# A streaming encoder layer on eight cores: the opening's loads, row additions and convolution taps in another order

## The edit

The loads of tile 0's rows of x are issued behind block 0 instead of behind block 2; the five source rows move from slots 0 to 4 of the row buffer to slots 3 to 7, and only rows 4 and 0 are spread before the first projection, the others behind it. GpSimd adds row 4 to tile 0's rows ahead of its tap sums, sums 14 taps of chunk 3 instead of 18 (VectorE takes 17 instead of 13), and runs the sample's windows before the first norm. VectorE takes the taps of chunk 0 as two sums (even and odd taps, one for each of two PSUM banks), in one stretch, and adds them at the end. TensorE runs 7 taps of chunk 1 ahead of block 1, and block 1 of tile 1 ahead of tile 0's output projection; ScalarE and VectorE take the gate of that block earlier to match.

```diff
--- before.py
+++ after.py
@@ -92,7 +92,7 @@
 
 
 
-K_DVE, K_POOL = range(0, 13), range(13, KC)
+K_DVE, K_POOL = range(0, 17), range(17, KC)
 
 LATE = (8, 10, 12, 14, 16, 18, 20)
 
@@ -193,7 +193,7 @@
         diag += [mixf[:, 1024:1152]]
 
         ts = acc[:, 1, 0:8 * TS].rearrange("p (a n) -> p a n", a=8)
-        rowsrc = xrt[0:1, 0:5, :]
+        rowsrc = xrt[0:1, 3:8, :]
         onerow = lnq[0:1, 0:128]
         xrb = xrt[:].rearrange("p a n -> p (a n)").bitcast(BF16)
         ring = [wring[i][:] for i in range(NB)] + [xrb[:, 8192:12288], xrb[:, 12288:16384]]
@@ -527,27 +527,29 @@
                 mm.then_inc(s_tb.h, s_tb.tick(h))
 
         def pe_program():
-            for i in (4, 0, 1, 2):
+            for i in (4, 0):
                 pe_rows(i)
             pe_inproj_first()
             pe_inproj(0, 0, ("f", 0), (2, 3))
             pe_inproj("s", 0, ("f", 0))
-            pe_rows(3)
+            for i in (1, 2, 3):
+                pe_rows(i)
+            pe_conv_first(range(0, 7))
             pe_inproj(0, 1, ("f", 1))
             pe_inproj("s", 1, ("f", 1))
-            pe_conv_first(range(0, 6))
+            pe_conv_first(range(7, 12))
             pe_inproj(0, 2, ("f", 2))
             pe_inproj("s", 2, ("f", 2))
-            pe_conv_first(range(6, 22))
+            pe_conv_first(range(12, 22))
             pe_fold()
             pe_conv_first(range(22, KC))
             pe_inproj(1, 0, ("f", 0), (0, 1))
             pe_stats(0)
             pe_inproj(1, 0, ("f", 0), (2, 3))
+            pe_inproj(1, 1, ("f", 1))
             pe_wout(0, (0, 3), (0, 4), (0,))
             pe_stats("s")
             pe_wout(0, (0, 3), (0, 4), (1, 2, 3))
-            pe_inproj(1, 1, ("f", 1))
             pe_wout("s", (0, 3), (0, 4))
             pe_turn_rows(0, ("f", 2))
             for j in range(8):
@@ -828,13 +830,14 @@
                 act_silu(t, c)
 
         def act_program():
-            for i, f in ((4, 1.0 / ALPHA), (0, ALPHA), (1, ALPHA), (2, 1.0)):
+            for i, f in ((4, 1.0 / ALPHA), (0, ALPHA)):
                 act_row(i, f)
             act_glu(0, 0)
             act_glu(0, 1)
             act_glu("s", 0)
             act_glu("s", 1)
-            act_row(3, 1.0)
+            for i, f in ((1, ALPHA), (2, 1.0), (3, 1.0)):
+                act_row(i, f)
             act_glu(0, 2)
             act_glu(0, 3)
             act_glu("s", 2)
@@ -865,6 +868,8 @@
             act_rstd_conv(0)
             for c in range(4):
                 act_silu(0, c)
+            act_glu(1, 2)
+            act_glu(1, 3)
             for c in range(4):
                 act_prep("s", c)
             act_conv_ln("s")
@@ -883,9 +888,11 @@
                     break
                 for c in range(3):
                     act_nb(i, c)
-                act_glu(nx, 2)
+                if i > 0:
+                    act_glu(nx, 2)
                 act_nb(i, 3)
-                act_glu(nx, 3)
+                if i > 0:
+                    act_glu(nx, 3)
                 act_hT(i, 0)
                 if i > 0:
                     act_uhist(nx)
@@ -987,40 +994,46 @@
 
         def dve_tap_first(c, k):
 
+
             wk = params[:, P_CW + c * KC + k:P_CW + c * KC + k + 1]
-            o, src = C[c // 2 % 2 if c < 3 else 0], v0[:, c, k:k + TT]
-            if k == 0:
+            o, src = C[k % 2 if c == 0 else c - 2], v0[:, c, k:k + TT]
+            back = 2 if c == 0 else 1
+            if k < back:
                 dve.wait_ge(s_zero, "v")
                 dve.wait_ge(s_v, (0, c))
-                if c == 3:
+                if c > 0:
                     dve.wait_ge(s_acc, (0, 0))
-                dve.e.tensor_scalar(out=o[:], in0=src, scalar1=wk, scalar2=pcol(P_CB, c) if c < 3 else 0.0, op0=ALU.mult,
+                dve.e.tensor_scalar(out=o[:], in0=src, scalar1=wk, scalar2=pcol(P_CB, c) if c < 3 and k == 0 else 0.0, op0=ALU.mult,
                                     op1=ALU.add).then_inc(s_tap.h, s_tap.tick((0, c, k)))
-            elif k == KC - 1:
+            elif c == 2 and k == KC - 1:
                 dve.wait_ge(s_tap, (0, c, k - 1))
                 dve.e.scalar_tensor_tensor(out=acc[:, c, :], in0=src, scalar=wk, in1=o[:], op0=ALU.mult,
                                            op1=ALU.add).then_inc(s_acc.h, s_acc.tick((0, c)))
             else:
-                dve.wait_ge(s_tap, (0, c, k - 1))
-                dve.e.scalar_tensor_tensor(out=o[:], in0=src, scalar=wk, in1=o[:], op0=ALU.mult,
+                dve.wait_ge(s_tap, (0, c, k - back))
+                out = acc[:, 0, :] if c == 0 and k == KC - 2 else o[:]
+                dve.e.scalar_tensor_tensor(out=out, in0=src, scalar=wk, in1=o[:], op0=ALU.mult,
                                            op1=ALU.add).then_inc(s_tap.h, s_tap.tick((0, c, k)))
 
         def dve_taps_first():
-            for k in range(14):
+            for k in range(KC):
                 dve_tap_first(0, k)
                 yield
+            dve.wait_ge(s_tap, (0, 0, KC - 1))
+            dve.wait_ge(s_tap, (0, 0, KC - 2))
+            dve.e.tensor_tensor(out=acc[:, 0, :], in0=C[0][:], in1=acc[:, 0, :], op=ALU.add).then_inc(s_acc.h, s_acc.tick((0, 0)))
+            yield
+            done = 0
             for k in range(KC):
-                if k + 14 < KC:
-                    dve_tap_first(0, k + 14)
-                    yield
                 dve_tap_first(2, k)
                 yield
-                if 17 <= k < 17 + len(K_DVE):
-                    dve_tap_first(3, K_DVE[k - 17])
+                if (k + 1) * len(K_DVE) // (KC - 1) > done and done < len(K_DVE):
+                    dve_tap_first(3, K_DVE[done])
+                    done += 1
                     yield
             dve.wait_ge(s_tap, (0, 3, K_DVE[-1]))
             dve.wait_ge(s_pa, len(K_POOL) - 1)
-            dve.e.tensor_tensor(out=acc[:, 3, :], in0=C[0][:], in1=acc[:, 3, :], op=ALU.add).then_inc(s_acc.h, s_acc.tick((0, 3)))
+            dve.e.tensor_tensor(out=acc[:, 3, :], in0=C[1][:], in1=acc[:, 3, :], op=ALU.add).then_inc(s_acc.h, s_acc.tick((0, 3)))
 
         def step(taps, n):
             for _ in range(n):
@@ -1195,11 +1208,10 @@
             dve_glu(0, 0)
             step(taps, 5)
             dve_glu(0, 1)
-            step(taps, 9)
+            step(taps, 27)
             dve_glu(0, 2)
-            step(taps, 4)
             dve_glu(0, 3)
-            step(taps, 8)
+            step(taps, 14)
             for c in range(4):
                 dve_glu("s", c)
             step(taps, 200)
@@ -1214,6 +1226,8 @@
             for c in range(4):
                 dve_norm(0, c)
             dve_conv_sample(1)
+            dve_glu(1, 2)
+            dve_glu(1, 3)
             dve_pairs("s", 0)
             dve_pairs("s", 1)
             for i in tiles:
@@ -1242,8 +1256,9 @@
                     if i == 0 and c == 0:
                         dve_conv_ln("s")
                 dve_nmean1(i, 3)
-                dve_glu(nx, 2)
-                dve_glu(nx, 3)
+                if i > 0:
+                    dve_glu(nx, 2)
+                    dve_glu(nx, 3)
                 if i == 0:
                     dve_sums1("s", 0)
                 dve_hT(i, 1)
@@ -1502,6 +1517,8 @@
             pool_cast((0, 4))
             for k in range(10, KC):
                 pool_diag(k)
+            for c in range(4):
+                pool_x1(0, c)
             for n in range(1, len(K_POOL)):
                 pool_tap_sum(n)
             pool_window(0, 0)
@@ -1510,16 +1527,13 @@
             pool_cast((0, 6))
             pool_window(0, 2)
             pool_window(0, 3)
-            for c in range(3):
-                pool_x1(0, c)
             pool_cast((0, 7))
+            pool_windows_sample()
+            pool_x1("s", 0)
             pool_rstd1(0, 0)
-            pool_x1(0, 3)
             pool_rstd1(0, 1)
             pool_cast((0, 8))
-            pool_windows_sample()
             pool_rstd1(0, 2)
-            pool_x1("s", 0)
             pool_rstd1(0, 3)
             pool_first_pass()
             for i in tiles:
@@ -1638,14 +1652,16 @@
             sp_load(s_hv, rtmp[0][:, 4 * PH:4 * PH + 4 * CH], sc_in)
             sp_load(s_hu, rtmp[0][:, 0:4 * PH], sp_in)
             sp_load(s_rc, rcnt[:], rcnt_in)
+            sp.wait_ge(s_cast[0], ("f", 0))
+            sp.wait_ge(s_sp, (0, 1))
+            for c in range(4):
+                sp_x(0, c)
             sp.wait_ge(s_cast[1], ("f", 1))
             sp_load(s_wp, rtmp[1][:], w_pool)
             sp.wait_ge(s_cast[2], ("f", 2))
             sp.wait_ge(s_sp, (3, 1))
             for h in range(2):
                 sp_load(s_wu[h], xrt[:, 4:8, h * 512:(h + 1) * 512], wblk[3 + h].rearrange("p (a n) -> p a n", a=8)[:, 0:4, :])
-            for c in range(4):
-                sp_x(0, c)
             sp_x("s", 0)
             sp_state("s")
             for b in range(3):
```

## The computation

```python
SEQ, D_MODEL, D_FF = 8192, 1024, 4096      # one prompt of 8192 frames and one sample of 16 frames for each core
def trunk_layer(x, hist_pool, hist_conv, pos0, ...):
    z = x @ w_in + b_in                    # (B, L, 512 + 2 * 512)
    u, a, g = z[..., :512], z[..., 512:1024], z[..., 1024:]
    v = a * jax.nn.sigmoid(g)              # GLU
    u_ext = concat([hist_pool, u]); v_ext = concat([hist_conv, v])
    # pool_mixer: trailing mean over windows 2/4/8/16 minus the token, a 128x128 map for each group
    # conv_mixer: causal depthwise convolution (31 taps), LayerNorm over 512 channels, swish
    mix = concat([pool_mixer(u_ext, pos0, w_pool, pool_scale), conv_mixer(v_ext, ...)])
    h = layer_norm(DN_ALPHA * x + mix @ w_out + b_out, ln1_g, ln1_b)
    f = jnp.square(jax.nn.relu(h @ w_up)) @ w_down
    y = layer_norm(DN_ALPHA * h + f, ln2_g, ln2_b)
    return y, u_ext[:, -15:], v_ext[:, -30:]
```

## Baseline

| | |
|---|---|
| time, median of 3 runs | 2521.56 us (2511.97 to 2997.73) |
| profiled execution, its own time | 2496.29 us |
| its span, slowest core | 2495.3 us (cores 2488.6 to 2495.3) |
| granted TensorE clock, mean of a core | 0.994 to 0.996 |
| busy: PE (TensorE matmul) | 2451.4 us, 98% |
| busy: DVE (VectorE) | 1957.2 us, 78% |
| busy: ACT (ScalarE) | 1140.4 us, 46% |
| busy: POOL (GpSimd) | 1294.1 us, 52% |
| chain that ended last, by engine | PE 93%, DMA 2%, POOL 2% |

### Profiler output for the unedited kernel

The page is one execution under the profiler, slowest core; times in us unless marked ns, Lnnn a source line. Parts: engine busy times, 40 slices in busy tenths (PEclk is TensorE's granted clock), DMA queues, the critical chain, the costliest instruction groups (busy, mean ns, idle before and its releaser), DMA issues.

```text
span 2495.3 us, 40559 instructions; the slowest of 8 cores (2488.6 to 2495.3 us)
## 1 busy us (share of the span) xinstructions
PE 2451.4 (98%) x12174; PEld 1138.4 (46%) x12174; DVE 1957.2 (78%) x3228; ACT 1140.4 (46%) x1746; POOL 1294.1 (52%) x984
## 2 busy tenths in 40 slices
PE   9789999999999999999999999999999999999998
PEld 4345444444444444444444444444444444444463
DVE  5877697887969788796977879788796978879713
ACT  4453471534626254462625537263552625446270
POOL 4774283562917357281644818265391735639160
PEclk9999999999999999999999999999999999999999
DMA  9679599654747465474755647464464746546453
GB/s 184 183 136 209 174 229 252 213 176 157 225 149 230 152 190 199 167 217 149 229 153 172 216 157 227 148 222 160 167 219 144 242 150 202 180 165 203 144 178 103
DMA packets 78824, 459.68 MB, mean 184 GB/s; under 512 B 10865, under 2 KB 13169, under 8 KB 31761
## 3 DMA queue, kind: packets, MB, share of 16 engines
q1 hardware_dynamic: 61378, 380.42, 45.9%
q0 software_dynamic: 17232, 76.65, 15.1%
HBM read 446.33 MB, written 55.82 MB: 201 GB/s over the span
## 4 chain that ended last, share of the span: by engine, by line
PE 93%; DMA 2%; POOL 2%; issue 1%; DVE 1%; ACT 1%; POOLq 0%; ACTq 0%; DVEq 0%; SPq 0%
PE bank L446 33%; PE bank L464 32%; PE bank L313 13%; PE bank L409 8%; PE bank L494 2%; PE bank L424 1%; DMA sb_wring<-wscr 1%; PE bank L479 1%; PE bank L340 1%; POOL sb_acc L1398 1%; DMA wscr<-sb_wring 1%; DMA sb_wring<-wblk 1%; PE bank L352 1%; PE bank L390 0%; POOL sb_xrt L1482 0%
## 5 line engine op out<-in xcount | busy, mean ns | idle before, releaser
L979 DVE SCALAR_TENSOR_TENSOR bank<-sb_vext,sb_params,bank 128x512 f32<-128x512 f32 x1740 | 1154.4, 751 | 0.0
L446 PE MATMUL bank<-sb_hT,sb_wring 128*128 128x512 bf16 x3904 | 847.7, 380 | 0.5 <-DMA sb_wring<-wblk 0.5
L464 PE MATMUL bank<-sb_wring,sb_rb 128*128 128x512 bf16 x3808 | 829.4, 380 | 5.5 <-DMA sb_wring<-wscr 5.5
L446 PEld LDWEIGHTS bank<-sb_hT,sb_wring 128*128 128x128 bf16 x3904 | 381.9, 98 | 461.2 <-issue 3.1
L464 PEld LDWEIGHTS bank<-sb_wring,sb_rb 128*128 128x128 bf16 x3808 | 372.5, 98 | 453.0 <-issue 8.4
L1459 POOL TENSOR_TENSOR sb_stat<-sb_stat,sb_mhalf 128x1 f32<-128x1 f32 (+1 forms) x65 | 37.9, 583 | 732.3 <-DVE sb_stat L1183 732.3
L790 ACT ACTIVATE sb_rtmp<-bank 128x512 f32<-128x512 f32 (+1 forms) x525 | 307.5, 586 | 204.4 <-PE bank L446 202.0
L800 ACT ACTIVATE sb_rb<-sb_rtmp 128x512 bf16<-128x512 f32 (+1 forms) x524 | 324.9, 620 | 49.3 <-ACT sb_rtmp L790 1.5
L313 PE MATMUL bank<-sb_xT,sb_wring 128*128 128x512 bf16 x1440 | 323.2, 379 | 0.0
L1170 DVE TENSOR_TENSOR sb_xrt<-bank,sb_xrt 128x512 f32<-128x512 f32 x128 | 88.2, 689 | 283.5 <-PE bank L464 268.1
L692 ACT ACTIVATE sb_tmp<-sb_acc 128x512 f32<-128x512 f32 x64 | 38.2, 622 | 563.6 <-DVE sb_acc L984 563.1
(11 more groups left out here) (161 smaller groups left out, 1958.0 us busy)
## 6 DMA issues: line engine op xcount, KB each, us to landing
sb_wring<-wscr SPq DMA_DIRECT2D x305, 1024.0 KB, 5.6
sb_xrt<-xp SPq DMA_DIRECT2D x64, 512.0 KB, 14.7
yp<-sb_xrt POOLq DMA_DIRECT2D x60, 512.0 KB, 5.7
sb_wring<-wblk POOLq DMA_DIRECT2D x21, 1024.0 KB, 16.3
wscr<-sb_wring SPq DMA_DIRECT2D x18, 1024.0 KB, 14.6
sb_xT<-xpt POOLq DMA_DIRECT2D x15, 1024.0 KB, 16.2
sb_xrt<-wblk POOLq DMA_DIRECT2D x4, 1024.0 KB, 18.8
wscr<-sb_xrt SPq DMA_DIRECT2D x3, 1024.0 KB, 9.0
```

Source lines behind the costliest of these rows:

```text
L446: mm = pe.e.matmul(out, w[:, k, i * 128:(i + 1) * 128], HT(t)[:, k, 0:T], start=k == 0, stop=k == 7)
L464: mm = pe.e.matmul(o[0:n, :], rb[:, m, c * 128:(c + 1) * 128], w[:, k, :], start=qd == 0 and k == 0, stop=qd == 3 and k == 7)
L979: dve.e.scalar_tensor_tensor(out=o[:], in0=src, scalar=wk, in1=o[:], op0=ALU.mult, op1=ALU.add).then_inc(s_tap.h, s_tap.tick((t, c, k)))
```

## Expected

TensorE, busy 98% of the span, was taken as the bound. Saved waits of 7 + 4 = 11 us less 1 to 3 us for a later convolution gave 9 to 10 us; from 2521.56 us it predicted 2508 us, range 2488 to 2522.

## On the chip

New time over old: 0.9942, so faster.

| | before | changed |
|---|---|---|
| median of 20 runs | 2518.44 us | 2509.51 us |
| ratio, from 16 runs of before and 13 of the changed kernel | | 0.9942, 95% interval 0.9922 to 0.9963 (about 14.6 us less) |
| profiled execution, its own time | 2496.29 us | 2512.98 us |
| its spans, eight cores | 2488.6 to 2495.3 us | 2487.6 to 2511.9 us |

What follows compares the result with a forecast made beforehand.

Steps and rivals of the forecast that it cites:

- The waits at the first output projection: TensorE's 8.62 us hole filled by tile 1's second block (7 us), the 4.37 us wait for windows gone: 11 us together.
- The later convolution: Opening: with spreads now behind the first projection, the first chunk's convolution ends 0 to 3 us later, not earlier.
- TensorE would stand still where the spreads had been: Before the first projection: about 7 us of spreads go, 4 come back; TensorE mostly waits for transfers instead, no gain counted.
- Delayed weight blocks, the strongest way to the other side: Opening: 2 MB of rows loaded beside blocks 1 and 2 delay both; TensorE waits 10 to 15 us, time about 2525 us.
- This change can only shift the whole program.: Whole kernel: TensorE runs nearly without a wait after the opening, so only losses of the first 150 us can be recovered.

Runs made afterwards that it cites:

- the third chip: The changed kernel without an edit, run again beside the kernel before on a third chip: ratio 0.9954 (0.9927 to 0.9981).

## Afterwards

### Why the prediction was right, and what of it was not

**The main cause.** The change itself gains about 4 us: with every core at full clock the medians are 2501.6 and 2497.4 us on one chip (interval of the difference 2.0 to 6.5 us) and 2500.8 and 2497.1 us on another. It agrees in size with the 4.6 us by which TensorE starts tile 0's up projection earlier: 10.3 us saved at the first output projection less a convolution that ends 5.7 us later. The other 10 of the 14.6 us measured in the first comparison come with the granted clock. A run in which two or more cores are granted 0.81 for 150 to 163 us of the first 330 us takes 14 to 18 us longer (medians 2511.4 against 2497.0 us in the changed kernel, 2518.5 against 2500.8 us in the kernel before). On the third chip this struck 5 of 14 runs of the kernel before (2515.3 to 2520.5 us) and none of 10 of the changed one. In the first comparison 15 of 16 runs of the kernel before lay at 2511.9 to 2521.6 us, and 9 of 13 of the changed one at 2494.9 to 2498.9 us. That those 15 had such cores is inferred: their time is that of the runs in which it was seen, and none of 43 runs of this kernel with all cores at full clock took more than 2505.4 us, but the clocks of the 15 were not recorded.

**The predicted time, 2508 us, and its range held, in the larger part by luck; its reason explains a third of the gain.** The text subtracted 9 to 10 us of saved waits from a base that, as was found later, itself goes up by some 15 us with the clock. Like with like the gain is 4 us, less than half of what was forecast, and the clock made up the rest. The kernel before had been timed at 2512 to 2522 us and profiled at 2496.29 us; that gap of 16 us was larger than the whole forecast gain, and the prediction did not ask what it was. Its sum has two slips besides: 11 us less 1 to 3 us is 8 to 10 us, not 9 to 10, and 2508 us lies 13.6 us below the 2521.56 us that it names as its start; it fits the middle of 2512 to 2522 us.

**The waits at the first output projection, forecast 11 us: 10.3 us.** From the end of the convolution to the up projection 64.7 us passed before and 54.4 us after, by the medians of eight cores; on the cores at full clock TensorE's idle time there fell from 18.4 to 9.1 us, so this is saved waiting as forecast. The second block of tile 1 filled the hole, and the wait for the sample's windows went. That GpSimd had added the rows by then was a condition of it: with the second block and the sample's windows moved ahead but the row additions left late, all four in a row, TensorE waited 6.9 us again, because VectorE's addition of 16 columns took 2.31 us beside GpSimd's row additions and 0.17 us without them, and two gates 5.53 us instead of about 1.4 us. The Trainium skill, page "SBUF — State Buffer", section "SBUF: two separate sides", says that VectorE (with two inputs in SBUF) and GpSimd lock a shared port pair for a whole instruction and the other blocks. The traces agree: GpSimd's row additions took about 2.5 us each (10.15 us for four), and the small addition beside them took nearly as long.

**The later convolution, forecast 0 to 3 us: 5.7 us. This term was mis-sized.** The forecast did foresee that TensorE would stand still where the spreads had been (it waited 2.0 to 5.4 us for the activations, and the first projection started only 2.5 us earlier). It missed what followed: all eight cores ran at the lower clock level (0.5) for 6.8 to 10.2 us from about 30 us on, so twelve spread instructions took 6.8 to 8.9 us where three times the old price would be 5.9 us, and the first fourteen convolution matmuls 7.7 to 8.9 us where they took 6.3 us at full clock. With two of the spreads put back in front, the lower clock near 30 us went on five cores, but TensorE then waited 1.6 to 4.9 us further on, at the end of a chain that begins with the landing of tile 0's last rows at 54 us. So the clock is a part of the 5.7 us and not the whole; how they divide was not measured. 10.3 less 5.7 is the 4.6 us by which the up projection started earlier.

**Delayed weight blocks, the strongest way to the other side** (rows loaded beside blocks 1 and 2 hold both up, 10 to 15 us of waits, 2525 us): it did not come. TensorE waited 0.8 to 1.4 us for block 0 on seven cores, and for neither of the others. The loads of rows were felt, but on GpSimd, as just told.

**"This change can only shift the whole program."** On cores at full clock that is about what it does; but the order of the opening also changed how often cores lose clock, which the forecast did not have. With the second block and the sample's windows moved ahead alone the up projection started 4.8 us earlier and cores at full clock ended 6.1 us earlier; with the new opening alone (early rows, taps and spreads in the new order) it started 3.2 us later and they ended 2.9 us later; with the whole change it started 4.6 us earlier (3.1 and 3.3 us in two more profiles), and they ended 3.4 and 5.2 us earlier on two chips. Single profiles do not show it that far: the advance of 4.2 us at tile 1's output projection was gone at tile 2's in the first profile (439.1 against 438.9 us; 443.1 and 437.3 us in the two later ones). What differs there is tile 1, where the weights' transfers end last: with 2 MB less to store its stretch fell from 157.4 to 149.3 us. The kernel before has one profile only, of one of its shorter runs (2496.29 us), so a few us between profiles prove little.

**What stays open** is why cores lose clock. It goes with the order of the program in the opening and with the chip, by no simple rule. Runs with such cores: the kernel before 0 of 19, 0 of 15 and 5 of 14 on three chips; the second block and the sample's windows moved ahead and nothing else, 3 of 3; the changed kernel 4 of 13, 0 of 10 and 0 of 10; the same with two spreads put back in front of the first projection, 5 of 5; with the new opening alone, 0 of 9; with less stored in tile 1, 3 of 8. So a small edit can bring such runs where the kernel before has none. On two chips the changed kernel had fewer of them than the kernel before (on the first by inference); the pause that it puts in front of the first projection is not shown to be the reason, since kernels with that pause had such runs too.

### What to carry to other kernels

Where runs and profile of the same kernel differ by more than the change can bring, look at the granted clock of every core first, and compare runs with all cores at full clock with each other; the slowest of eight cores sets the time, so two cores at 0.983 can hide 6 us that the other six have gained. Taking work away in front of a wait for a transfer bought little here (2.5 us of 6.8), and the clock fell behind the new wait: move the work, then see what TensorE does meanwhile. Filling a hole on TensorE is worth its length only if the engines behind it are free by then; here GpSimd's row additions had to go first.

### What the runs showed of the hardware

Beside its two levels, TensorE's clock was granted at 0.81 on some cores for 150 to 163 us of the opening, from 77 to 81 us on in two kernels and from 167 us in a third, in pairs of neighbours (4 and 5 in the first comparison's profile, with 6 and 7 of the same die at full clock). The Trainium skill, page "TensorE: Matmul & The Clock Gate", Part 1, tells of a peak-current limiter that takes a whole die to 13/16 of the clock. The level agrees (0.81); the reach does not, since here two cores of a die had it and the other two did not.
